# A hybrid encoder step on eight cores: the first stage fed from the transposed input, with pairwise means and no transposes

## The diff under test

x is no longer read as tiles of tokens. Each chunk of 416 tokens is read from the transposed input xT (already used for the residual), into one of three buffers; chunk 0 comes in four parts, the others in two. ScalarE squares x elementwise (SQUARES gives chunk and unit after which each half is squared). For chunk 0 eight fp32 matmuls with a matrix of 1/1024 add up the squares over all 1024 dimensions and give the mean on every partition; for later chunks GpSimd first adds the eight blocks pairwise (tree) and one fp32 matmul follows. ScalarE makes the reciprocal root from it (ms), and VectorE writes one block of hT per instruction (ht), spread over the units of the chunk before (NORMS). Transposes, their copies, the gain broadcast and the tile statistics are gone. All ten units (k 0 and 1, q 0 to 7) of a chunk run in a row; k and v weights lie in four fixed blocks, the ring holds q 0 to 7. The head means are made for two units at once (banks 5 and 6), with one logarithm and one exponential of 832 columns for both. The set-up of the bias table moves from the end of chunk 0 to the end of chunk 1, and one memset of the pooling buffer moves to the end of the stage, since its memory now holds x and the fixed weights before. The work of all other stages is the same.

```diff
+SQUARES = ((1, 0, 0, 1), (1, 1, 0, 2), (2, 0, 1, 1), (2, 1, 1, 2), (3, 0, 1, 8), (3, 1, 1, 9), (4, 0, 2, 4), (4, 1, 2, 5))
+MEANS = ((0, 6), (1, 6), (2, 1), (3, 0))
+NORMS = {(c, n): range(2 * (n - 6), 2 * (n - 5)) for c in range(2) for n in range(6, 10)}
+NORMS.update({(c, n): range(n - 4 + c, n - 3 + c) for c in range(2, 4) for n in range(4 - c, 12 - c)})
+
+STATIC = (("k", 0, 0), ("k", 1, 0), ("v", 0, 0), ("v", 1, 0))
...
     def unit(typ, i, c):
         step("qa", typ, i, c, banks=[bk.rot(0, 5)], blocks=[(typ, i, 0)])
-        flush()
         waiting.append((typ, i, c))
-
-    def flush():
-        while waiting:
-            step("qb", *waiting.pop(), banks=[bk.use(5)])
-
-    def turn():
-        nt[0] += 1
-        return bk.use(6 + nt[0] % 2)
-
-    def xb(t):
-        step("xb", t, banks=[turn()])
+        if len(waiting) == 3:
+            step("qb", waiting.pop(0), waiting.pop(0))
 
     def values(t):
         for sq in range(1 if t < NT else 2):
-            step("v", t, sq, banks=[turn()], blocks=[("v", 0, 0), ("v", 1, 0)])
-
-    step("gain", banks=[bk.use(0), bk.use(1)])
-    step("xa", 0)
-    for t in NEW_TILES[0]:
-        if t < 3:
-            step("xa", t + 1)
-        xb(t)
-        if t < 3:
-            values(t)
+            step("v", t, sq, banks=[bk.use(7)], blocks=[("v", 0, 0), ("v", 1, 0)])
+
+    def mean(c):
+        step("ms", c, banks=[bk.use(7)])
+
+    def norms(c, ks):
+        for k in ks:
+            step("ht", c, k)
+
+    for p in range(4):
+        step("sq", 0, p)
+    mean(0)
+    norms(0, range(8))
     for c in range(NCH):
-        nxt = NEW_TILES[c + 1] if c + 1 < NCH else []
-        old = NEW_TILES[c][3:] if c == 0 else NEW_TILES[c]
-
-
-        for n, (typ, i) in enumerate([("k", 0), ("k", 1), ("q", 0), ("q", 1), ("q", 2), ("q", 3)]):
+        for n, (typ, i) in enumerate([("k", 0), ("k", 1)] + [("q", i) for i in range(8)]):
             unit(typ, i, c)
-            for t in nxt[n:n + 1]:
-                step("xa", t)
-            for t in old[n:n + 1]:
-                values(t)
-            if n >= 2:
-                for t in nxt[n - 2:n - 1]:
-                    xb(t)
-        if c == 0:
-            step("setup", banks=[bk.use(5)])
+
+            for cs, p, cw, nw in SQUARES:
+                if (cw, nw) == (c, n):
+                    step("sq", cs, p)
+                    if p == 1:
+                        step("tree", cs)
+            if (c, n) in MEANS:
+                mean(c + 1)
+            n0 = 4
+            if 0 <= n - n0 < len(TILES[c]):
+                values(TILES[c][n - n0])
+            if (c, n) in NORMS:
+                norms(c + 1, NORMS[c, n])
+        if c == 1:
+            step("setup", banks=[bk.use(7)])
     step("toeplitz")
-    for i in range(4, 8):
...
-        xbuf = gpf[:, 0:XS * 1024].rearrange("p (i c) -> p i c", i=XS)
-        hp = gaf[:, 0:2048].bitcast(BF16).rearrange("p (i c) -> p i c", i=4)
-        junk = gaf[:, 2048:2560].bitcast(BF16)
-        gain_bc = gaf[:, 2560:3584]
-        sqr = gaf[:, 3584:4416].bitcast(BF16).rearrange("p (i c) -> p i c", i=4)
-        rst = gaf[:, 4416:4416 + 4 * CH].rearrange("p (i c) -> p i c", i=4)
-        kf = gaf[:, 6080:6400].rearrange("p (b c) -> p b c", b=2)
-        vo = gaf[:, 6400:7168].rearrange("p (i c) -> p i c", i=3)
-        S_sb = gaf[0:16, 7168:7552]
-        G_sb = gaf[0:32, 7552:7936]
-        tb = gaf[0:32, 7936:7952]
-        ones_f = gaf[0:1, 7952:8080]
-        esink = gaf[:, 8080:8160].rearrange("p (i c) -> p i c", i=5)
-        eparts = gaf[:, 8160:8176].bitcast(BF16).rearrange("p (i c) -> p i c", i=2)
-        g_row = qm[0:1, 0, :].bitcast(F32)[:, 0:1024]
+        xbuf = [gpf[:, 8 * CH * i:8 * CH * (i + 1)].rearrange("p (k c) -> p k c", k=8) for i in range(2)]
+        xbuf.append(arena[:, AT:AT + 8 * CH].rearrange("p (k c) -> p k c", k=8))
+        fixed = arena[:, AT + 8 * CH:AT + 8 * CH + 2048].bitcast(BF16).rearrange("p (i c) -> p i c", i=4)
+        rst = gpf[:, 16 * CH:20 * CH].rearrange("p (i w c) -> p i w c", i=2, w=2)
+        sqf = gaf[:, 0:3328].rearrange("p (k c) -> p k c", k=8)
+        sqr = gaf[:, 3328:4160].bitcast(BF16).rearrange("p (i c) -> p i c", i=4)
+        rsx = gaf[:, 4160:4992].rearrange("p (i c) -> p i c", i=2)
...
+        pb56 = psum[:, 5 * 512:7 * 512].rearrange("p (f c) -> p f c", f=2)
...
         def ring_block(blk):
+            if blk in STATIC:
+                return fixed[:, STATIC.index(blk), :].rearrange("p (k c) -> p k c", k=8)
             return ring[:, number[blk] % RING, :].rearrange("p (k c) -> p k c", k=8)
...
-        NX = NT + 1
-
-        def x_load(e, t):
-            n = 128 if t < NT else 32
-            e.dma_start(out=xbuf[0:n, t % XS, :], in_=x[t * 128:t * 128 + n, :]).then_inc(x_in[t % XS], 16)
+        def x_load(e, c):
+            for p in range(2):
+                e.dma_start(out=xbuf[c % 3][:, 4 * p:4 * p + 4, :].rearrange("p k c -> p (k c)"), in_=xT[2 * c + p]).then_inc(x_in[2 * (c % 3) + p], 16)
...
-            for t in range(4):
-                x_load(e, t)
+            for p in range(4):
+                e.dma_start(out=xbuf[0][:, 2 * p:2 * p + 2, :].rearrange("p k c -> p (k c)"), in_=xT[p // 2, :, (p % 2) * 2 * CH:(p % 2 + 1) * 2 * CH]).then_inc(x0_in[p], 16)
             e.dma_start(out=pars[:, :], in_=par).then_inc(par_in, 16)
-            for t in range(4, XS):
-                x_load(e, t)
+            x_load(e, 1)
...
+            e.wait_ge(w_in[4], 16)
+            x_load(e, 2)
...
-                if kind == "xa":
-                    t, = a
-                    if t + XS < NX:
-                        e.wait_ge(hp_done, t + 1)
-                        x_load(e, t + XS)
+                if kind == "ht":
+                    c, k = a
+                    if k == 7 and c + 3 < NCH:
+                        e.wait_ge(h_done, 8 * (c + 1))
+                        x_load(e, c + 3)
...
+            e.memset(ones_f, 1.0 / D).then_inc(ones_done, 1)
...
+            load_fixed(0)
+
+            e.wait_ge(x0_in[2], 16)
+            load_fixed(1)
+            for i in range(3):
                 load(i)
-
-            e.wait_ge(x_in[3], 16)
-            for i in range(4, RING):
+            load_fixed(2)
+            load_fixed(3)
+            for i in range(3, RING):
...
+                if kind == "toeplitz":
+
+                    e.wait_ge(*full(("v", NT, 1)))
+                    e.wait_ge(*full(("qa",) + units[-1]))
+                    e.wait_ge(h_done, 8 * NCH)
+                    e.memset(U[:, 0, :, 0:16], 0.0).then_inc(halo, 1)
+                elif kind == "tree":
+
+                    c, = a
+                    n = 4 * (c - 1)
+                    e.wait_ge(xsq_done, 4 + 2 * (c - 1) + 1)
+                    e.tensor_tensor(out=sqf[:, 0:2, :], in0=sqf[:, 0:2, :], in1=sqf[:, 2:4, :], op=ALU.add).then_inc(tree, 1)
+                    e.wait_ge(xsq_done, 4 + 2 * (c - 1) + 2)
+                    e.tensor_tensor(out=sqf[:, 4:6, :], in0=sqf[:, 4:6, :], in1=sqf[:, 6:8, :], op=ALU.add).then_inc(tree, 1)
+                    e.wait_ge(tree, n + 2)
+                    e.tensor_tensor(out=sqf[:, 0:2, :], in0=sqf[:, 0:2, :], in1=sqf[:, 4:6, :], op=ALU.add).then_inc(tree, 1)
+                    e.wait_ge(tree, n + 3)
+                    e.tensor_tensor(out=sqf[:, 0, :], in0=sqf[:, 0, :], in1=sqf[:, 1, :], op=ALU.add).then_inc(tree, 1)
...
-                if kind == "gain":
-                    for i in range(2):
-                        b, u = banks[i]
-                        e.wait_ge(filled[b], u)
-                        e.activation(out=gain_bc[:, i * 512:(i + 1) * 512], in_=pb[b][:, :], func=AF.Copy).then_inc(emptied[b], 1)
-                elif kind == "xa":
-                    t, = a
-                    n = 128 if t < NT else 32
-                    e.wait_ge(x_in[t % XS], 16 * (t // XS + 1))
-                    e.activation(out=junk[0:n, :], in_=xbuf[0:n, t % XS, :], func=AF.Square, scale=1.0 / 32.0, accum_out=st[0:n, t, 0:1]).then_inc(stat, 1)
-                    e.wait_ge(stat, 3 * t + 1)
-                    e.activation(out=st[0:n, t, 1:2], in_=st[0:n, t, 0:1], func=AF.Ln, bias=EPS).then_inc(stat, 1)
-                    e.wait_ge(stat, 3 * t + 2)
-                    e.activation(out=st[0:n, t, 2:3], in_=st[0:n, t, 1:2], func=AF.Exp, scale=-0.5).then_inc(stat, 1)
+                if kind == "sq":
+                    c, p = a
+                    if c == 0:
+                        ks = slice(2 * p, 2 * p + 2)
+                        e.wait_ge(x0_in[p], 16)
+                    else:
+                        ks = slice(4 * p, 4 * p + 4)
+
+                        e.wait_ge(*full(("ms", c - 1)))
+                        e.wait_ge(x_in[2 * (c % 3) + p], 16 * (2 if c == 4 else 1))
+                    e.activation(out=sqf[:, ks, :], in_=xbuf[c % 3][:, ks, :], func=AF.Square).then_inc(xsq_done, 1)
+                elif kind == "ms":
+                    c, = a
```

(185 more changed lines are left out.)

38 lines of the change are left out of this document (18 added, 20 removed).

## The program it belongs to

```python
def rmsnorm(x, gain):
    xf = x.astype(jnp.float32)
    y = xf * lax.rsqrt(jnp.mean(xf * xf, axis=-1, keepdims=True) + EPS)
    return (y * gain.astype(jnp.float32)).astype(x.dtype)

def branch_inputs(x, norm_gain, w_in, q_gain, k_gain):
    h = rmsnorm(x, norm_gain)                 # x: (B, N, 1024)
    z = h @ w_in
    ...                                       # split: q | k | v | ag | pu | pg | ma | mp
    q = rmsnorm(q.reshape(B, N, N_HEADS, HEAD_DIM), q_gain)      # 16 heads of 64
    k = rmsnorm(k.reshape(B, N, N_KV_HEADS, HEAD_DIM), k_gain)   # 4 heads of 64
    v = v.reshape(B, N, N_KV_HEADS, HEAD_DIM)
    return q, k, v, ag, pu, pg, ma, mp

def merge(x, attn_o, ag, pool_o, pg, ma, mp, w_attn_br, w_pool_br, w_out):
    a = (attn_o * jax.nn.silu(ag)) @ w_attn_br
    p = (pool_o * jax.nn.silu(pg)) @ w_pool_br
    return x + (jax.nn.sigmoid(ma) * a + jax.nn.sigmoid(mp) * p) @ w_out
```

## Baseline

| | |
|---|---|
| median of 3 runs | 742.37 us (738.9 to 742.82) |
| profiled execution, its own time | 742.84 us |
| its span on the slowest core, core 5 (cores: 730.9 to 741.3) | 741.3 us |
| TensorE (PE) busy | 666.0 us (90%), granted clock of core 5 on average 0.972 |
| ScalarE (ACT) busy | 337.9 us (46%) |
| VectorE (DVE) busy | 296.9 us (40%) |
| GpSimd (POOL) busy | 171.3 us (23%) |

### One profiled run, no edit

The page is one execution under the profiler, slowest core; times in us unless marked ns, Lnnn a source line. Parts: engine busy times, 40 slices in busy tenths (PEclk is TensorE's granted clock), DMA queues, the critical chain, the costliest instruction groups (busy, mean ns, idle before and its releaser), DMA issues.

```text
span 741.3 us, 12247 instructions; the slowest of 8 cores (730.9 to 741.3 us)
## 1 busy us (share of the span) xinstructions
PE 666.0 (90%) x3868; PEld 349.8 (47%) x3868; DVE 296.9 (40%) x466; ACT 337.9 (46%) x596; POOL 171.3 (23%) x233
## 2 busy tenths in 40 slices
PE   4778787999999999986777999999986999999998
PEld 2444444555555555542322444444443555555554
DVE  2465543330003355445778344544642211221243
ACT  4376744883333333356776775767531111111100
POOL 3000001000007867230010123222310332233310
PEclk9999978999999999998999999999998999999999
DMA  8968847112120213130012343544587455443373
GB/s 202 243 185 100 118 113 118 30 29 43 30 43 15 41 18 58 15 57 1 1 22 75 58 72 57 73 73 71 87 191 206 97 122 136 105 104 57 58 184 149
DMA packets 36270, 64.08 MB, mean 86 GB/s; under 512 B 3665, under 2 KB 18193, under 8 KB 36210
## 3 DMA queue, kind: packets, MB, share of 16 engines
q0 software_dynamic: 17552, 31.27, 27.6%
q1 hardware_dynamic: 18656, 32.05, 16.1%
q10 hardware_dynamic: 2, 0.00, 0.0%
HBM read 82.39 MB, written 12.64 MB: 128 GB/s over the span
## 4 chain that ended last, share of the span: by engine, by line
PE 66%; ACT 10%; issue 8%; DMA 7%; POOL 4%; DVE 4%; ACTq 0%; SPq 0%; DVEq 0%; POOLq 0%
PE psum L965 56%; DMA ring<-wts 3%; ACT ga L699 2%; PE psum L1044 2%; ACT arena L729 2%; PE psum L1070 2%; PE psum L1074 2%; PE psum L1021 2%; ACT ga L674 2%; DMA yT<-xrx 1%; ACT ga L701 1%; PE psum L1060 1%; DMA yT<-pw_sb 1%; POOL arena L634 1%; POOL arena L638 1%
## 5 line engine op out<-in xcount | busy, mean ns | idle before, releaser
L965 PE MATMUL psum<-hT,ring 128*128 128x416 bf16 x2000 | 382.3, 346 | 13.4 <-DVE hT L810 5.0
L965 PEld LDWEIGHTS psum<-hT,ring 128*128 128x128 bf16 x2000 | 195.0, 99 | 178.8 <-issue 35.8
L585 POOL DMA_DIRECT2D ring<-wts x116 | 63.3, 548 | 321.1 <-PE psum L965 308.4
L729 ACT ACTIVATE arena<-psum 128x1024 bf16<-128x1024 f32 (+1 forms) x70 | 65.2, 932 | 27.9 <-PE psum L1044 25.6
L788 ACT ACTIVATE arena<-psum 128x416 bf16<-128x416 f32 x48 | 24.8, 517 | 111.7 <-PE psum L965 111.6
L933 DVE SCALAR_TENSOR_TENSOR arena<-arena,psum 128x416 f32<-128x416 bf16 x48 | 28.2, 588 | 105.1 <-PE psum L965 105.1
L863 DVE TENSOR_TENSOR arena<-arena 128x1024 bf16<-128x1024 bf16 (+1 forms) x70 | 46.3, 666 | 53.3 <-ACT arena L729 38.9
L965 PE MATMUL psum<-ga,ring 128*128 128x416 bf16 x320 | 64.3, 345 | 0.0
L965 PE MATMUL psum<-gp,ring 128*128 128x416 bf16 x320 | 63.0, 340 | 0.0
L965 PE MATMUL psum<-qm,ring 128*128 128x416 bf16 x320 | 58.1, 339 | 4.3 <-DVE xrx L947 1.9
L891 DVE TENSOR_TENSOR arena<-arena 128x860 f32<-128x860 f32 (+1 forms) x20 | 21.4, 1072 | 74.0 <-ACT arena L753 67.4
(11 more groups left out here) (84 smaller groups left out, 632.8 us busy)
## 6 DMA issues: line engine op xcount, KB each, us to landing
ring<-wts POOLq DMA_DIRECT2D x116, 256.0 KB, 4.7
gp<-x SPq DMA_DIRECT2D x16, 512.0 KB, 14.1
yT<-arena SPq DMA_DIRECT2D x28, 208.0 KB, 1.9
arena<-xT SPq DMA_DIRECT2D x6, 832.0 KB, 4.3
scr<-ga SPq DMA_DIRECT2D x1, 3072.0 KB, 33.6
arena<-scr SPq DMA_DIRECT2D x4, 512.0 KB, 7.8
pw_sb<-xT SPq DMA_DIRECT2D x6, 208.0 KB, 4.5
xrx<-xT SPq DMA_DIRECT2D x6, 208.0 KB, 4.4
```

The source lines that it names most:

```text
L585: e.dma_start(out=ring[:, i % RING, :], in_=wts[STORED.index((typ, j))]).then_inc(w_in[i % RING], 16)
L729: e.activation(out=praw[0:nk, n % 2, :, 0:4 * nq], in_=pb01[0:nk, :, 0:4 * nq], func=AF.Exp, scale=0.125).then_inc(sc_gone, 1)
L965: ins = e.matmul(pb[b][:, 0:CH], lhsT=wb[:, kc, :], rhs=src[:, kc, cols(c)], start=(kc == 0), stop=(kc == 7))
```

## Expected

The prediction took the first stage as bound by latency and loads for 125 us, then by TensorE and ScalarE. 47 + 85 + 2 gave 134 us, 26 us saved, counted as 24: 718 us, range 707 to 730.

## On the chip

The edit cost 1.6% of the run time.

The changed kernel took 752.93 us (median of 4 runs, 751.97 to 753.61), against 741.18 us before (4 runs). The ratio is 1.016, with a 95% interval of 1.0126 to 1.0193: 1.6% slower, clear of the noise, where 718 us was forecast.

What follows compares the result with a forecast made beforehand.

Steps and rivals of the forecast that it cites:

- 24 us were to be saved: Whole kernel: 26 us saved in the first stage, counted as 24 to allow for a low clock.
- The stage before is bound by latency and loads, not by work: First stage before the change: bound by latency and loads for 125 us, by TensorE and ScalarE only at its end.
- TensorE has 19.9 us of work per chunk, so a chunk takes 21.3 us and four take 85 us: First stage, chunks after chunk 0: 19.9 us of TensorE work each, taken as 21.3 us, four chunks 85 us.
- the tail: End of the first stage, after the four chunks: 2 us, added to 47 + 85 to give 134 us.
- The sum: TensorE per chunk: ten units 15.4 us, 3.4 value tiles 3.0 us, one fp32 mean about 1.5 us, together 19.9 us.
- the rate of the units of q 4 to 7: End of the first stage before: 13 units at 1.54 us in 20 us, TensorE busy 19.06 us.
- Removed work is gained time: First stage: transposes (12.0 us of TensorE, 12.9 us idle before them), copies, narrow statistics and the q 4 wait go.
- First unit near 25 us, chunk 0 ends near 47 us: Start of the first stage: first unit starts near 25 us instead of 28, and chunk 0 ends near 47 us.
- Low clock costs a few us: First stage: if the clock dips to 7 and 8 tenths again, a few us are lost, so 24 us saved.
- The way to slower: First stage: five banks held per pair, ScalarE behind late x, 5.5 us per pair; kernel 746 us; slower had chance 0.04.
- Later stages only shift: Stages after the first: they only start earlier or later, with no other change in time claimed.
- the 134 us of the forecast: End of the first stage: 47 + 85 + 2 of tail is 134 us, 26 us saved.

## Afterwards

### Why the prediction was wrong

The kernel became 1.6% slower (741.18 to 752.93 us) where 24 us were to be saved. The main cause: VectorE works through its program in order, and the change puts what TensorE needs next, the copy of a value tile out of the one bank for them and the hT blocks of the next chunk, behind the two products of a pair of units. These wait for the pair's means and then for ScalarE, where the newest unit's square (0.52 us), a logarithm (0.86 us) and an exponential (0.90 us), both of 832 columns, follow each other. A value tile finished at 129.14 us was copied out from 131.55 us on, with VectorE idle before the products for 2.83 us, and the next tile waited 1.57 us for its bank. TensorE waited 12.5 us for value copies and 15.2 us for hT. With only the order changed, value tiles ahead of the mean and its products, the kernel took 739.9 us; with the hT blocks ahead of the products too it took 733.0 us, and the first stage ended at 146.3 us instead of 167.6 us. The work was the same in all three. A part of this gain is of another kind: 3.8 us were value tiles that waited for the bank they share with the fp32 mean, and at the head of chunk 2 the new order keeps VectorE's writes clear of GpSimd's additions. With those additions left out in both orders, which takes the second part away, the same two moves are still worth 23.3 us (745.9 to 722.6 us).

Point by point:

- *The stage before is bound by latency and loads, not by work.* Right: TensorE waited 35.8 us in its 160 us. Of the 6.73 us read as its wait for the weights of q 4, TensorE itself waited 4.3 us; the rest ran beside its work.
- *TensorE has 19.9 us of work per chunk, so a chunk takes 21.3 us and four take 85 us.* This is the step that failed. Counted from the first matmul of each chunk they took 30.2, 31.4, 27.3 and 30.4 us, 119.4 us together, the tail included for which the forecast had 2 us more. The sum was one of work, with 1.4 us for waits, made for a stage that had just been read as bound by waits. I took the rate of the units of q 4 to 7, where nothing but units ran, and did not follow the bank of the value tiles to the instruction that frees it: one value tile to the next but one took 6.64 us for two units and two tiles, with about 4.9 us of matmuls in it. Once the order was mended and each unit had its own mean, a unit with its tile took 2.46 us, TensorE back to back, and with the order mended and the additions left out chunks 2 and 3 took 20.9 and 20.6 us. The rate that I had assumed exists, but not in the order that the change has.
- *Removed work is gained time.* The transposes' 12.0 us and the gain's 3.7 us went, but the fp32 means cost 13.7 us (8.8 of them for chunk 0; the later ones 1.2 us each, where the sum had 1.5). TensorE's busy time of the stage went from 123.6 to 121.8 us only.
- *GpSimd's additions were not in the sum.* They got no price. While they ran, VectorE's writes of hT took up to 2.33 us instead of 0.65, and four of them 7.38 us, at the head of chunk 2. With the additions left out (so that the mean is of one block only) no write took over 0.66 us and the kernel 745.9 us, 7.1 less; in the mended order leaving them out was worth 10.4 us. The Trainium skill, "SBUF — State Buffer", section "Who interferes with whom", has the rule: a VectorE instruction with two inputs in SBUF contends with a GpSimd instruction that reads SBUF. The trace agrees: the hT write reads x and the reciprocal root, both in SBUF, and took 0.65 us alone and 2.33 us beside an addition of 2.1 us, while a product of the pair, with one input in PSUM, took 0.65 us also beside an addition.
- *First unit near 25 us, chunk 0 ends near 47 us.* The end came true by luck. The first unit's first matmul started at 18.3 us and that of the next chunk at 47.2 us, so chunk 0 took 28.9 us and not 22. Between 20.5 and 51.1 us the clock was 0.89, and TensorE waited 7.0 us: 2.4 for hT, 1.9 for the logarithm of the fp32 mean, 1.5 for a value copy, 1.2 for a square.
- *Low clock costs a few us.* The granted clock was 0.91 between 20 us and the end of the stage, where it had been 0.93 before. It was no main cause: with the value tiles moved it was 0.91 still, and 13.1 us came off. It was 0.95 with the hT blocks moved too, 0.97 with the additions gone as well, but 0.94 with one mean per unit in that order. What it costs by itself these runs don't separate.
- *The way to slower: pairs hold the banks too long, and ScalarE stands behind a late x; 165 us for the stage, 746 us for the kernel.* The stage's time is nearly what came, with half the mechanism. One mean per unit took 739.8 us in the changed kernel's order, 13.2 us less, so the pair's long chain was the second ingredient; but TensorE waited for the value bank and hT, not for the five banks of the units (at most 0.2 us for a product), and ScalarE never waited for x after the first chunk.
- *Later stages only shift.* True up to about 330 us (164 us from the first gate to the last, in both). Behind that the kernel after took about 3.5 us longer, mean of 8 cores, at the same work; early in the attention stage the clock was 0.74 in one stretch of 20 us on four of five cores, where it had been 0.91 on four cores before. All six other runs with the new first stage were 2.1 to 5.0 us longer there too. Why is not settled.

With the order mended and the additions left out the stage ended at 138.3 us, near the 134 us of the forecast. So the sum's work was about right; its waits, 21 us through the order and 8 us through the additions, were missing. The costs overlap and don't add up exactly: undoing the pairing was worth 12.0 us of the stage in the old order and 3.5 us in the new one.

### What to carry to other kernels

When work is merged into wider, rarer instructions, look at what stands behind them on each engine that works in order: an instruction that is ready but queued behind one with a long chain costs the reader of its result the whole chain. Follow every buffer that an engine takes in turns to the instruction that frees it, and emit copies and norms that free or feed TensorE ahead of products that wait for ScalarE. A rate read from a clean stretch prices the work; what the new mix of steps makes the engine wait for has to be added to it.

### What the runs showed of the hardware

- VectorE's fp32 scalar_tensor_tensor of 416 columns with two SBUF inputs took 0.64 to 0.65 us alone and up to 2.33 us while GpSimd added fp32 tiles of 832 columns (1.9 to 2.4 us each); at the head of chunk 2 the two went in turns, three writes 2.2 us apart beside additions that started 2.0 to 2.4 us apart. The same operation with one input in PSUM took at most 0.653 us, also beside an addition.
- Merging two ScalarE instructions of 416 columns (0.51 and 0.55 us) into one of 832 gave 0.86 and 0.90 us: 53.1 us of busy time became 43.9 us in the stage, on an engine that was not the limit.
- A fp32 mean of 416 columns cost TensorE 1.1 to 1.2 us on average (8.8 us for eight, 4.9 us for four) and 0.83 us at full clock, where a bf16 one took 0.18 us.
